# Spreading the adaptive blocks of a two-layer encoder trunk over the work behind them

## Chip, core and metric

The kernel runs on one core of a Trainium2 chip. The metric is the device time of one execution in microseconds (us); the times below are the median of three runs. Every number in a profile comes from one profiled execution.

## The reference

Two sequences of 512 tokens (width 1024) go through two layers and a last RMSNorm. A layer computes, in float32:

```
mod = silu(c) @ w_ada + b_ada                  # per sequence: 6 x 1024 values
sh1, sc1, gt1, sh2, sc2, gt2 = split(mod, 6)
hn = rmsnorm(x, g_mix) * (1 + sc1) + sh1
qkv = hn @ w_in                                # 2048 columns, three groups of heads
merged = [rmsnorm(windowed), rmsnorm(dense), rmsnorm(neighbourhood)]   # attention
x = x + gt1 * (merged @ w_out)
hn = rmsnorm(x, g_ffn) * (1 + sc2) + sh2
# expert choice: each of 16 experts takes its best 128 of the 1024 tokens
x = x + gt2 * scatter(gate * swiglu_expert(gather(hn)))
```

`w_ada` has 6144 columns: 24 MB a layer, for a product with two rows (one per sequence). The order of its columns is sh1, sc1, gt1, sh2, sc2, gt2, 1024 each.

## The kernel before, in words

All weights pass through a ring of six slots of 2 MB each (`RING`, `ring[j]`), loaded by SP (`load`, line 306) in the order of its queue, each load behind a wait for the slot's last reader. A weight of 2 MB is 1024 rows by 512 columns: `w_ada` has 12 such blocks a layer, `w_in` four (chunks 0 to 3), `w_out` two, an expert six. Each engine runs its own list of instructions in order. Semaphores alone tie the lists together.

**Adaptive stage** (`ada`: lines 717 to 731 on VectorE, 1125 to 1148 on TensorE). It stands at the head of each layer. For each of the 12 blocks TensorE multiplies the widened silu(c) with the block (line 1142: 8 products, into four strips of a bank), VectorE copies the bank (723), and TensorE turns the copy with four small products (1131), so that the values lie along partitions. Block n + 1 is multiplied ahead of the turn of block n. When all 12 are turned, VectorE adds the bias and folds the gains of the norms (727, 730) into the tile `mods`, which everything later in the layer reads.

**Mixing** (`attend`), once for each sequence of a layer. It begins with projections: four tiles of 128 tokens, each with four chunks of `w_in`. For a tile VectorE sums squares (743), POOL takes the power -1/2 (`powers`, line 370), VectorE scales (746), TensorE transposes (1167), ScalarE applies scale and shift from `mods` (474) and rounds a high half (482), VectorE the low half (754). Chunks 0 and 1 are plain float32 products (1192). Chunks 2 and 3 are made of three products of rounded halves (1188 to 1190); ScalarE writes the weight's high half into slots 4 and 5 (`in_high`, 488) and VectorE its low half in place (`in_low`, 762).

Then come the heads. `schedule` writes out 86 slots, and each engine walks through that one list: in slot k TensorE issues the scores of heads k and k + 1 (1267, even slots), values of an earlier pair (1284) and the transposes of head k - 2 (1297); VectorE finds the minimum (848, 864), ScalarE takes the exponential (565). Sixteen heads make a tile of queries. Beside them stand the side items, all through the one bank 7, with a count of filling and freeing it (`side_full`, `side_free`, numbered by `SIDE`): in slot 10 the router's shift (1338), then for each tile the merged heads, the output projection in quarters (1329 to 1331), the transposes for the router and its product. In slots 8 to 23 ScalarE and VectorE also split `w_out` (556, 276). For the first sequence of a layer the list ends with the first norms and projections of the next one.

**Routing** (`route`): softmax over the experts, eight rounds of finding the eight best on VectorE, a turn of the indices on TensorE (1378), then POOL gathers tokens (408) and TensorE transposes them (1389) for the first expert.

**Experts**: 24 pieces of products for each expert, in which ScalarE and VectorE split weights while TensorE multiplies; POOL gathers ahead and scatters results into x in HBM (423). After a layer's last scatter ScalarE loads x again (692).

**POOL's queue** begins with c, the constants, a wait for the fourth load of the ring and the copy of the second sequence into the residual in HBM (362), then `prepare` (375, 376) and `attend`, which holds the powers for all norms.

Of the kernel before, what the change touches and what calls it, by code (L numbers as in the profile page):

```python
# [20 lines left out]
TURNS = ADA // 512 // RING + SEQS + EXPERTS  # L21
# [14 lines left out]
R_BIAS, R_GMIX, R_GFFN, R_GGRP, R_SINK, R_GAIN, R_END = 0, 48, 56, 64, 72, 80, 464  # L36
# [26 lines left out]
AFTER += [(25 + 4 * half + quarter, f"out_{half}{quarter}") for half in range(2) for quarter in range(4)]  # L63
AFTER += [(33, "norm"), (34, "normed"), (34, "turn_0"), (35, "turn_1"), (36, "router_0"), (37, "router_1")]
# [20 lines left out]
def piece(n):  # L85

    if n < D_FIRST:
# [11 lines left out]
         ("gate_rows",), ("gate_copy",), ("shift",))  # L99


def schedule(s=SEQS - 1):

    out = []
    for k in range(SLOTS):
        out.append(("slot", k // 16, k))
        if k < len(START):
            out += [(name, 0, k) for name in START[k]]
        for i in range(TILES):
            out += [(name, i, k) for at, name in AFTER if 16 * i + at == k]  # L110
        if s + 1 < SEQS:
            out += [(name, 0, k) for at, name in NEXT if at == k]
    return out


SIDE_ITEMS = ("merged_0", "merged_1", "out_03", "out_13", "turn_0", "turn_1", "router_1")
SIDE = {("shift", 0): 1}
for _kind, _i, _k in schedule():
    if _kind in SIDE_ITEMS:
        SIDE[_kind, _i] = len(SIDE) + 1  # L120


def trunk(nc, x, c, w_ada, w_in, w_out, w_router, w_gate, w_up, w_down, g_final, consts, params, bias_rows, y):
# [3 lines left out]
    with ctx:  # L127
# [23 lines left out]
        rows_t = sb("rows_t", [P, R_END])  # L151
        sinks = rows_t[:, R_SINK:R_SINK + 8]
        gain_b = rows_t[:, R_GAIN:R_END].rearrange("p (h d) -> p h d", d=HD)
        mods = sb("mods", [P, M_END, SEQS])
# [35 lines left out]

        h_hi = [merged_hi, rounded("h_hi1", [P, KT, P], place["gate"])]
# [32 lines left out]
        layer_in = sem("layer_in")  # L224
# [71 lines left out]

        block = ctx.enter_context(nc.Block())
# [3 lines left out]
        def _(sp):  # L301
            gate_v, up_v, down_v = (w.rearrange("l e n p c -> (l e) n p c") for w in (w_gate, w_up, w_down))

            def load(j, src, at, n):

                sp.dma_start(ring[j][:, :, :].rearrange("p k f -> p (k f)"), src[at:at + 1, n, :, :].rearrange("o p c -> (o p) c"))\
                    .then_inc(slot_loaded[j], 16)

            for layer in range(LAYERS):
                for n in range(ADA // 512):  # L310
                    j = n % RING
                    if n >= RING:
                        sp.wait_ge(ada_mm, 12 * layer + n - RING + 1)
                    elif layer:
                        sp.wait_ge(piece_done, PIECES * (EXPERTS * layer - 1) + LAST_PIECE[j])
                    load(j, w_ada, layer, n)
                for s in range(SEQS):
                    it = layer * SEQS + s
                    for n in range(MIX_CHUNKS):
                        if s == 0:  # L320
                            sp.wait_ge(ada_mm, 12 * layer + RING + n + 1)
                        elif n < 2:
                            sp.wait_ge(proj_done, PROJ * it)
                        else:
                            sp.wait_ge(side_full, len(SIDE) * (it - 1) + SIDE["out_13", TILES - 1])
                        load(n, w_in, layer, n)
# [8 lines left out]
                    for n in range(2):  # L335
                        load(4 + n, w_out, layer, n)
                for e in range(EXPERTS):
                    q = layer * EXPERTS + e
                    for j, (w, n) in enumerate([(gate_v, 0), (up_v, 0), (gate_v, 1), (up_v, 1), (down_v, 0), (down_v, 1)]):
                        if e:  # L340
                            sp.wait_ge(piece_done, PIECES * (q - 1) + LAST_PIECE[j])
                        elif j == 2:
                            sp.wait_ge(side_full, len(SIDE) * it + SIDE["out_13", TILES - 1])
                        load(j, w, q, n)
# [8 lines left out]
        def _(pool):  # L353
# [19 lines left out]
            def prepare(layer):  # L373

                pool.dma_start(rows_t[:, :], params[layer:layer + 1, :, :].rearrange("o p c -> (o p) c")).then_inc(layer_in, 16)
# [3 lines left out]
            def attend(layer, s):  # L379
# [8 lines left out]
                for kind, i, k in schedule(s):  # L388
# [38 lines left out]

            for layer in range(LAYERS):
                prepare(layer)
# [3 lines left out]
                for e in range(TOKENS):  # L433
                    gather(layer, e)
                experts(layer)
# [9 lines left out]
        def _(act):  # L445
# [6 lines left out]
            act.wait_ge(slot_loaded[5], 16)  # L452
# [12 lines left out]
            def normed(layer, s, i):  # L465
# [3 lines left out]
                elif i and it:  # L469
                    act.wait_ge(side_full, len(SIDE) * (it - 1) + SIDE["out_13", TILES - 1])  # L470
                for k in range(KT):
                    if k % 4 == 0:
                        act.wait_ge(h_turned, 8 * it + 2 * i + k // 4 + 1)
                    ins = act.activation(tile_h[i][:, k, :], bank[k // 4][:, (k % 4) * P:(k % 4 + 1) * P],
                                         ACT.Identity, scale=mods[:, M_SC1 + k, s:s + 1],
                                         bias=mods[:, M_SH1 + k, s:s + 1])
# [7 lines left out]
            def in_high(layer, s, ch):  # L484

                act.wait_ge(slot_loaded[ch], (layer * TURNS + s) * 16 + 48)
# [3 lines left out]
            def attend(layer, s):  # L490
# [56 lines left out]
                for kind, i, k in schedule(s):  # L547
                    if kind == "slot":
                        if 0 <= k - SPLIT_FROM < 16:

                            half, kk = (k - SPLIT_FROM) // 8, (k - SPLIT_FROM) % 8
                            if kk == 0:
                                act.wait_ge(slot_loaded[4 + half], (layer * TURNS + s) * 16 + 48)
# [32 lines left out]
                    if kind in ("merged_0", "merged_1"):  # L586
                        half = int(kind[-1])
                        act.wait_ge(side_free, len(SIDE) * it + SIDE[kind, i])
                        if i:
                            act.wait_ge(side_full, len(SIDE) * it + SIDE["out_13", i - 1])  # L590
                        part_h = slice(4 * half, 4 * half + 4)
                        act.activation(merged_hi[:, part_h, :], hT[0][:, part_h, :], ACT.Copy).then_inc(merged_hi_ready, 1)
                    if kind in ("turn_0", "turn_1"):
                        half = int(kind[-1])
                        act.wait_ge(side_full, len(SIDE) * it + SIDE[kind, i])
# [975 lines left out]
```

## Time and profile before

| | us |
|---|---|
| median of 3 runs (2609.37 to 2609.77) | 2609.63 |
| the profiled execution | 2607.95 |
| its span, first to last instruction | 2606.1 |
| TensorE busy | 2366.2 (91%) |
| VectorE busy | 1634.3 (63%) |
| ScalarE busy | 1367.7 (52%) |
| shares of the chain that ended last | TensorE 81%, VectorE 8%, DMA 7% |
| loads of `w_ada`: 24 of 2 MB, median to landing | 23.3 |
| mean granted TensorE clock, share of full | 0.953 |

The busy times overlap. The chain follows the work that ended last back to what released it, so its shares say who set the time; they don't say what a shorter stage would be worth. An idle time in square brackets stands with the engine or transfer whose event ended it. The share of the clock is 1.0 at 2.4 GHz and 0.5 at 1.2 GHz, the two levels that are granted.

### The profile page before, as it was taken

What the parts mean: (1) busy time and instruction counts of PE and PEld (TensorE: products, weight loads), DVE (VectorE), ACT (ScalarE), POOL (GpSimd) and SP (SyncE); (2) the same over time, 40 slices, a digit from 0 to 9 for tenths busy, and PEclk for the clock granted to TensorE, in tenths of its full rate; (3) what the DMA queues carried; (4) which work ended last, traced back from release to release, by engine and by line L of the source; (5) the groups of instructions that cost most, each with busy time, mean ns of one, the idle gap of its engine ahead of it and who ended that gap; (6) DMA issues with size and microseconds to landing.
All of it is one profiled execution on the core that took longest, in us unless ns stands there. A gap on an engine that the chain in (4) does not pass through costs nothing.

```text
span 2606.1 us, 31907 instructions
## 1 busy us (share of the span) xinstructions
PE 2366.2 (91%) x11642; PEld 1659.5 (64%) x11642; DVE 1634.3 (63%) x2692; ACT 1367.7 (52%) x2525; POOL 225.1 (9%) x198
## 2 busy tenths in 40 slices
PE   5999889989499999999979988899986999999994
PEld 2556666656377777777736666665654777777773
DVE  1447645575477777787624565527646777777774
ACT  0326423353277777777513453325424777777773
POOL 0000000000001101111000000000000110111102
PEclk8899989999699999999979999899997999999997
DMA  9503121300489999999990301303016999999995
GB/s 404 222 1 130 50 79 63 130 17 25 172 311 368 379 370 385 374 368 380 358 414 18 130 26 40 126 1 130 33 40 257 360 377 372 377 381 368 379 361 188
DMA packets 54282, 583.86 MB, mean 224 GB/s; under 512 B 6094, under 2 KB 6094, under 8 KB 22864
## 3 DMA queue, kind: packets, MB, share of 16 engines
q1 hardware_dynamic: 36288, 514.87, 48.2%
q0 software_dynamic: 14384, 54.36, 7.0%
q10 hardware_dynamic: 3456, 12.58, 1.3%
q8 instruction: 96, 1.57, 0.2%
q14 instruction: 58, 0.48, 0.1%
HBM read 544.04 MB, written 39.85 MB: 224 GB/s over the span
## 4 chain that ended last, share of the span: by engine, by line
PE 81%; DVE 8%; DMA 7%; issue 2%; ACT 1%; POOL 1%; SPq 0%; POOLq 0%; ACTq 0%; DVEq 0%
PE bank L1408 9%; PE bank L1192 7%; PE bank L1416 7%; PE bank L1417 7%; PE bank L1418 7%; PE bank L1429 5%; PE bank L1430 5%; PE bank L1431 5%; DMA ring<-in_w_ada 4%; PE bank L1267 3%; PE bank L1284 3%; PE bank L1297 3%; PE bank L1329 3%; PE bank L1330 2%; PE bank L1331 2%
## 5 line engine op out<-in xcount | busy, mean ns | idle before, releaser
L1025 DVE TENSOR_TENSOR ring_r<-ring,w_hi 128x1024 fp32r<-128x1024 f32 x640 | 742.7, 1218 | 47.3 <-ACT w_hi L626 47.3
L626 ACT ACTIVATE w_hi<-ring 128x1024 fp32r<-128x1024 f32 x640 | 616.1, 1047 | 0.0
L1418 PE MATMUL bank<-w_hi,x_lo 128*128 128x512 f32 x768 | 302.1, 393 | 0.0
L565 ACT ACTIVATE pbuf<-pbuf,smin 128x256 f32<-128x256 f32 (+2 forms) x192 | 117.5, 612 | 260.8 <-DVE smin L848 249.8
L1408 PE MATMUL bank<-ring,hT 128*128 128x512 f32 x512 | 235.2, 603 | 3.5 <-issue 1.8
L1192 PE MATMUL bank<-ring,hT 128*128 128x512 f32 x512 | 226.5, 599 | 0.0
L1429 PE MATMUL bank<-w_hi,hid_hi 128*128 128x512 f32 x512 | 207.7, 406 | 0.0
L1430 PE MATMUL bank<-ring_r,hid_hi 128*128 128x512 f32 x512 | 201.3, 393 | 0.0
L1431 PE MATMUL bank<-w_hi,hid_lo 128*128 128x512 f32 x512 | 200.5, 392 | 0.0
L1192 PEld LDWEIGHTS bank<-ring,hT 128*128 128x128 f32 x512 | 97.1, 193 | 113.9 <-issue 113.8
L639 ACT ACTIVATE hT<-bank,mods 128x64 f32<-128x64 f32 x512 | 158.2, 427 | 20.2 <-PE bank L1389 20.2
L1418 PEld LDWEIGHTS bank<-w_hi,x_lo 128*128 128x128 f32 x768 | 145.0, 189 | 33.5
L1416 PE MATMUL bank<-w_hi,merged_hi 128*128 128x512 f32 x384 | 165.4, 431 | 0.0
L1416 PE MATMUL bank<-w_hi,x_hi 128*128 128x512 f32 x384 | 165.3, 431 | 0.0
L1408 PEld LDWEIGHTS bank<-ring,hT 128*128 128x128 f32 x512 | 98.7, 193 | 104.3 <-issue 97.1
L370 POOL TENSOR_TENSOR stat<-stat,neg_half 128x1 f32<-128x1 f32 (+2 forms) x88 | 68.4, 778 | 1042.7 <-DVE stat L928 511.8
L650 ACT ACTIVATE pbuf<-bank 128x512 f32<-128x512 f32 x64 | 38.4, 599 | 223.6 <-PE bank L1418 223.6
L1417 PE MATMUL bank<-ring_r,x_hi 128*128 128x512 f32 x384 | 151.2, 394 | 0.0
L1417 PE MATMUL bank<-ring_r,merged_hi 128*128 128x512 f32 x384 | 151.1, 393 | 0.0
L1267 PE MATMUL bank<-kT,qT 64*128 64x512 f32 (+2 forms) x512 | 124.0, 561 | 25.8 <-ACT pbuf L565 25.6
L1284 PEld LDWEIGHTS bank<-pbuf,V 128*64 128x64 f32 x1664 | 89.5, 136 | 89.3 <-issue 76.2
L1297 PE MATMUL bank<-con,pbuf 128*128 128x128 f32 x832 | 136.1, 283 | 0.0
(206 smaller groups left out, 4018.4 us busy)
## 6 DMA issues: line engine op xcount, KB each, us to landing
ring<-in_w_gate SPq DMA_DIRECT2D x64, 2048.0 KB, 11.0
ring<-in_w_up SPq DMA_DIRECT2D x64, 2048.0 KB, 10.8
ring<-in_w_down SPq DMA_DIRECT2D x64, 2048.0 KB, 9.6
ring<-in_w_ada SPq DMA_DIRECT2D x24, 2048.0 KB, 23.3
ring<-in_w_in SPq DMA_DIRECT2D x16, 2048.0 KB, 24.3
ring<-in_w_out SPq DMA_DIRECT2D x8, 2048.0 KB, 9.9
residual<-X POOLq DMA_DIRECT2D x16, 512.0 KB, 3.0
normed<-xn POOLq DMA_DIRECT2D x16, 512.0 KB, 3.1
```

The lines of the kernel that those rows point to most:

```text
L626: act.activation(w_hi[at % HI][:, :, :], ring[j][:, kk:kk + 2, :], ACT.Copy).then_inc(hi_ready, 1)
L1025: dve.tensor_tensor(ring_r[j][:, kk:kk + 2, :], ring[j][:, kk:kk + 2, :], full(w_hi[at % HI][:, :, :]), ALU.subtract).then_inc(lo_ready, 1)
L1192: ins = pe.matmul(out, tile_h[i][:, k, :], ring[ch][:, k, :], start=(k == 0), stop=(k == KT - 1))
L1267: pe.matmul(bank[v % 3][:, 0:nb * P], qT[rows, qp, i * P:(i + 1) * P], kT[rows, kp, lo * P:(lo + nb) * P], start=True, stop=True).then_inc ...
L1297: ins = pe.transpose(bank[3 + m % 2][:, b * P:(b + 1) * P], pbuf[:, m % 3, b * P:(b + 1) * P], ident)
L1408: ins = pe.matmul(out, hT[q % 2][:, k, :], ring[j][:, k, :], start=(k == 0), stop=False)
L1416: pe.matmul(out, hi, high, start=(k == 0), stop=False)
L1417: pe.matmul(out, hi, low, start=False, stop=False)
L1418: ins = pe.matmul(out, lo, high, start=False, stop=(k == KT - 1))
L1429: pe.matmul(out, hid_hi[:, k, :], high, start=(k == 0), stop=False)
L1430: pe.matmul(out, hid_hi[:, k, :], low, start=False, stop=False)
L1431: ins = pe.matmul(out, hid_lo[:, k, :], high, start=False, stop=(k == KT - 1))
```

## The change

The adaptive stage at the head of a layer goes. Its 24 blocks are computed in four places:

- Blocks 0 to 3 of the first layer (sh1, sc1) at the very start (`ada_first`), in slots 4, 5, 2 and 3 of the ring. Blocks 4 and 5 (gt1) in `ada_second`, which TensorE runs between chunks 1 and 2 of the first tile and VectorE after the first two norms.
- Blocks 6 to 11 of the first layer in the heads of its first sequence, blocks 0 to 6 of the second layer in those of its second sequence. They are side items `ada` and `ada_turn` in bank 7, in the slots of `STREAM`, all loaded one after another into slot 1 of the ring. VectorE copies bank 7 into slot 0.
- Blocks 7 to 11 of the second layer in the first layer's routing, four ahead of the turn of the indices and one behind it; ScalarE makes their copies (`stage_ada`).
- The second layer begins with its `w_in` loads, which SP issues as the last expert frees the slots.

The router's shift moves from slot 10 to slot 23 in all sequences. `mods` becomes one tile for each layer, and the bias columns get a tile of their own, loaded at the start. The loads of the next sequence's chunks 0 and 1, and of the first layer's first expert (slots 0 and 1 of the ring), wait for the end of the stream. POOL runs `prepare` for the second layer behind the first layer's first gathers. It issues the copy of the second sequence after the load of chunk 3 of `w_in`, ahead of the first `attend`.

```diff
+EARLY = 6
+SHIFT = 23
-         ("gate_rows",), ("gate_copy",), ("shift",))
+         ("gate_rows",), ("gate_copy", "silu"))
+STREAM = ((10, 12), (13, 15), (18, 20), (21, 23), (38, 39), (54, 55), (70, 71))
+STREAMED = ([(0, EARLY + g) for g in range(6)], [(1, g) for g in range(7)])
+ROUTED = [(1, n) for n in range(7, 12)]
...
+        for g, (multiply, turn) in enumerate(STREAM[:len(stream(it))]):
+            out += [("ada", g, k)] * (multiply == k) + [("ada_turn", g, k)] * (turn == k)
+        if k == SHIFT:
+            out.append(("shift", 0, k))
...
# SP
+                if layer == 0:
+                    for n, j in enumerate((4, 5, 2, 3)):
+                        load(j, w_ada, 0, n, ("ada", 0, n))
+                    for n in range(2):
+                        load(n, w_in, 0, n, ("in", 0, n))
+                    for n in range(4, EARLY):
+                        sp.wait_ge(ada_mm, n - 3)
+                        load(n, w_ada, 0, n, ("ada", 0, n))
+                    for n in range(2, MIX_CHUNKS):
+                        sp.wait_ge(ada_mm, n + 1)
+                        load(n, w_in, 0, n, ("in", 0, n))
+                else:
+                    for n in range(MIX_CHUNKS):
+                        sp.wait_ge(piece_done, PIECES * (EXPERTS * layer - 1) + LAST_PIECE[n])
+                        load(n, w_in, layer, n, ("in", layer * SEQS, n))
...
                     for n in range(2):
-                        load(4 + n, w_out, layer, n)
+                        load(4 + n, w_out, layer, n, ("out", it, n))
+                    for g, (at, n) in enumerate(stream(it)):
+                        if g:
+                            sp.wait_ge(side_full, SIDE[it, "ada", g - 1])
+                        load(1, w_ada, at, n, ("ada", at, n))
...
+                            if layer == 0:
+                                for r, (at, n_ada) in enumerate(ROUTED):
+                                    if r == 4:
+                                        sp.wait_ge(ada_mm, EARLY + 1)
+                                    load((4, 5, 2, 3, 4)[r], w_ada, at, n_ada, ("ada", at, n_ada))
+                        if e == 0 and layer == 0 and j >= 2:
+                            sp.wait_ge(ada_mm, EARLY + (3, 4, 5, 2)[j - 2])
...
# POOL
-            pool.wait_ge(slot_loaded[3], 16)
-            pool.dma_start(x_d[SEQ:SEQS * SEQ, :], x[SEQ:SEQS * SEQ, :]).then_inc(scattered, 16)
...
+            prepare(0)
+            pool.wait_ge(*arrived(("in", 0, 3)))
+            pool.dma_start(x_d[SEQ:SEQS * SEQ, :], x[SEQ:SEQS * SEQ, :]).then_inc(scattered, 16)
             for layer in range(LAYERS):
-                prepare(layer)
                 for s in range(SEQS):
                     attend(layer, s)
                 pool.wait_ge(idx_ready, layer + 1)
                 for e in range(TOKENS):
                     gather(layer, e)
+                if layer + 1 < LAYERS:
+                    prepare(layer + 1)
                 experts(layer)
...
# ScalarE, attend
-                    act.wait_ge(mods_ready, layer + 1)
+                    act.wait_ge(mods_ready, 12 if layer else 1)
                     normed(layer, s, 0)
                     normed(layer, s, 1)
-                    act.wait_ge(ada_mm, 12 * layer + 12)
+                    act.wait_ge(ada_mm, EARLY)
                     in_high(layer, s, 2)
                     in_high(layer, s, 3)
...
# VectorE
+            def ada_second():
+                for n in range(4, EARLY):
+                    copy_ada(n)
+                dve.wait_ge(ada_turned, EARLY)
+                shifted(0, 4, 2, bank[6][:, 32:48])
...
                     norm(layer, s, 0)
                     norm(layer, s, 1)
                     lower(layer, s, 0)
+                    if layer == 0:
+                        ada_second()
...
+                    if kind == "ada":
+                        dve.wait_ge(side_full, SIDE[it, kind, i])
+                        dve.tensor_copy(staged[i % 2], bank[7][:, :]).then_inc(side_free, 1)
+                    if kind == "ada_turn":
+                        dve.wait_ge(side_full, SIDE[it, kind, i])
+                        shifted(*stream(it)[i], 1, bank[7][:, 0:8], SIDE[it, kind, i])
...
# TensorE
                     for ch in chunks(i):
+                        if layer == s == i == 0 and ch == 2:
+                            ada_second()
...
+                    if kind == "ada":
+                        if i == 0:
+                            pe.wait_ge(silu_spread, it + 2)
+                            pe.wait_ge(gate_ready, gates[0])
+                        side_turn(i)
+                        pe.wait_ge(*arrived(("ada", *stream(it)[i])))
+                        multiply_ada(bank[7], 1).then_inc(side_full, 1)
+                        side += 1
+                    if kind == "ada_turn":
+                        side_turn(i)
+                        turn_ada(bank[7][:, 0:8], staged[i % 2]).then_inc(side_full, 1)
+                        side += 1
...
# TensorE, route
                 spread_gate(2)
+                if layer == 0:
+                    ada_routed(0, 4)
+                    ada_routed(1, 5)
+                    ada_routed_turn(0)
+                    ada_routed(2, 2)
+                    ada_routed_turn(1)
+                    ada_routed(3, 3)
+                    ada_routed_turn(2)
+                    ada_routed_turn(3)
                 pe.wait_ge(route_ready, layer + 1)
```

## Rows read from the trace of the kernel before

**Rows 1.** Chain of waits of the whole span: start us, us, what.
```profile
46.41 30.74 DMA ring<-in_w_ada
...
1313.31 30.24 DMA ring<-in_w_ada
```

**Rows 2.** Busy us by stretch: length, PE, PEld, DVE, ACT, POOL, clock, DMA, GB/s.
```profile
55.00:75.00 20.00, 17.05 (x84) 7.14 (x72) 2.07 (x3) 0.00 (x0) 0.00 (x0) 0.50 1.01 425
...
205.00:385.00 180.00, 159.11 (x1106) 113.01 (x1103) 112.35 (x264) 81.20 (x202) 12.41 (x21) 0.95 0.17 69
...
222.00:240.00 18.00, 13.99 (x123) 9.07 (x124) 17.69 (x46) 14.31 (x37) 0.70 (x1) 0.98 0.01 1
```

**Rows 3.** Timeline, layer 0 start: start us, us, engine, line, operation, tiles, count.
```profile
25.72 0.53 POOL L362 DMA_DIRECT2D residual<-in_x  x1 [22.62 <-DMA ring<-in_w_ada]
...
27.92 1.05 PE L1131 MATMUL bank<-con,pbuf 128*128 128x2 f32 x8
...
30.76 1.05 PE L1131 MATMUL bank<-con,pbuf 128*128 128x2 f32 x8
...
82.89 0.57 POOL L370 TENSOR_TENSOR stat<-stat,neg_half 128x1 f32<-128x1 f32 x1 [55.15 <-DVE stat L743]
...
89.44 15.43 PE L1192 MATMUL bank<-ring,hT 128*128 128x512 f32 x32
...
90.24 1.22 DVE L743 CUSTOM_DVE_ANT_0 xn<-X 128x1024 f32<-128x1024 f32 x1
...
94.31 9.17 DVE L762 TENSOR_TENSOR ring_r<-ring,ring_r 128x1024 fp32r<-128x1024 f32 x8 [0.17 <-ACT ring_r L488]
...
104.31 0.80 PE L1188 MATMUL bank<-ring_r,h_hi 128*128 128x512 f32 x1
```

**Rows 4.** Timeline, start of layer 1, then X read at the end.
```profile
1301.29 1.55 POOL L423 DMA_INDIRECT residual<-xn,idx_t  x1 [28.81 <-DVE xn L1056]
...
1315.49 1.77 ACTq L692 DMA_DIRECT2D X<-residual  x4
...
1354.86 1.22 DVE L743 CUSTOM_DVE_ANT_0 pbuf<-X 128x1024 f32<-128x1024 f32 x1
...
2586.08 1.06 ACT L700 ACTIVATE ring<-X 128x1024 f32<-128x1024 f32 x1 [20.76 <-issue]
```

**Rows 5.** Chain of waits, last scatter of the kernel.
```profile
2575.25 6.17 DMA residual<-xn,idx_t
```

**Rows 6.** Line 306, the one load (w_out) issued from 198.5 to 198.9 us.
```profile
DMA to landing us min/median/max: 7.7/7.7/7.7
```

**Rows 7.** Line 306, the loads issued from 199.4 to 199.8 us.
```profile
L306 SPq DMA_DIRECT2D ring<-in_w_in x1: 429/429/429, 199.6 to 199.6; - x1
...
DMA to landing us min/median/max: 13.1/15.3/17.5
```

**Rows 8.** Timeline of TensorE, slots 10 to 24 of the first heads.
```profile
211.94 1.86 PE L1338 MATMUL bank<-router_w,mods 128*128 128x16 f32 x16
...
213.64 0.64 PE L1297 MATMUL bank<-con,pbuf 128*128 128x128 f32 x4
...
217.78 1.13 PE L1267 MATMUL bank<-kT,qT 64*128 64x512 f32 x4
...
222.47 0.92 PE L1267 MATMUL bank<-kT,qT 64*128 64x384 f32 x4 [1.51 <-ACT pbuf L565]
...
230.02 0.92 PE L1267 MATMUL bank<-kT,qT 64*128 64x384 f32 x4 [0.86 <-ACT pbuf L565]
...
237.32 1.13 PE L1267 MATMUL bank<-kT,qT 64*128 64x512 f32 x4 [1.69 <-ACT pbuf L565]
```

**Rows 9.** Timeline, routing of layer 0.
```profile
705.11 0.37 PE L1378 MATMUL bank<-con,pbuf 64*128 64x64 f32 x1 [10.88 <-DVE pbuf L1010]
...
707.31 1.18 POOL L408 DMA_INDIRECT X<-normed,idx_t  x1 [26.00 <-DVE idx_t L1018]
...
711.78 1.97 PE L1389 MATMUL bank<-con,X 128*128 128x128 f32 x8 [6.31 <-DMA X<-normed,idx_t]
```

More of the change, by code:

```diff
@@ L151, in trunk @@
         rows_t = sb("rows_t", [P, R_END])
+        cols_t = sb("cols_t", [P, LAYERS, R_COLS])
         sinks = rows_t[:, R_SINK:R_SINK + 8]
         gain_b = rows_t[:, R_GAIN:R_END].rearrange("p (h d) -> p h d", d=HD)
-        mods = sb("mods", [P, M_END, SEQS])
+        mods_of = [sb(f"mods{layer}", [P, M_END, SEQS]) for layer in range(LAYERS)]
         gate = sb("gate", [P, D])
@@ L309, in _ @@
             for layer in range(LAYERS):
[L310 to L316, printed above, removed]
+                if layer == 0:
[13 more added lines that the diff above has]
+                        load(n, w_in, layer, n, ("in", layer * SEQS, n))
                 for s in range(SEQS):
                     it = layer * SEQS + s
[L319 to L326, printed above, removed]
+                    if s:
+                        for n in range(MIX_CHUNKS):
+                            if n >= 2:
+                                sp.wait_ge(side_full, SIDE[it - 1, "out_13", TILES - 1])
+                            elif stream(it - 1):
+                                sp.wait_ge(side_full, SIDE[it - 1, "ada_turn" if n == 0 else "ada", len(stream(it - 1)) - 1])
+                            else:
+                                sp.wait_ge(proj_done, PROJ * it)
+                            load(n, w_in, layer, n, ("in", it, n))
                     if it:
@@ L552, in attend @@
                             if kk == 0:
-                                act.wait_ge(slot_loaded[4 + half], (layer * TURNS + s) * 16 + 48)
+                                act.wait_ge(*arrived(("out", it, half)))
                             if k == SPLIT_FROM:
@@ new lines, in shifted @@
+            def shifted(layer, first, count, src, read=None):
+                at = slice(4 * first, 4 * first + 4 * count)
+                out = mods_of[layer][:, at, :]
+                gains = [(sc, g) for sc, g in ((M_SC1, R_GMIX), (M_SC2, R_GFFN)) if at.start < sc + 8 and sc < at.stop]
+                ins = dve.tensor_tensor(out, src.rearrange("p (m s) -> p m s", s=SEQS),
+                                        bc(cols_t[:, layer, R_BIAS + at.start:R_BIAS + at.stop], SEQS), ALU.add)
+                if read is not None:
+                    ins.then_inc(side_free, 1)
+                    dve.wait_ge(side_free, read)
+                for sc, g in gains:
+                    if read is None:
+                        chain.add(ins)
+                    lo, hi = max(at.start, sc), min(at.stop, sc + 8)
+                    out = mods_of[layer][:, lo:hi, :]
+                    ins = dve.scalar_tensor_tensor(out=out, in0=out, scalar=1.0,
+                                                   in1=bc(cols_t[:, layer, g + lo - sc:g + hi - sc], SEQS), op0=ALU.add, op1=ALU.mult)
+                if read is not None and not gains:
+                    dve.sem_inc(mods_ready, 1)
+                else:
+                    ins.then_inc(mods_ready, 1)
@@ new lines, in copy_ada, with ada_first @@
+            def copy_ada(n):
+                dve.wait_ge(ada_mm, n + 1)
+                if n >= 2:
+                    dve.wait_ge(ada_turned, n - 1)
+                dve.tensor_copy(early[n % 2], bank[4 + n % 2][:, :]).then_inc(ada_copied, 1)
+            def ada_first():
+                widen_silu()
+                for n in range(4):
+                    copy_ada(n)
+                dve.wait_ge(cols_in, 16 * LAYERS)
+                dve.wait_ge(ada_turned, 4)
+                shifted(0, 0, 4, bank[6][:, 0:32])
@@ new lines, in multiply_ada, with turn_ada @@
+            def multiply_ada(out, j):
+                for k in range(KT):
+                    strip = slice(STRIP * (k % 4), STRIP * (k % 4) + STRIP)
+                    ins = pe.matmul(out[strip, :], silu_wide[:, k, :], ring[j][:, k, :], start=(k < 4), stop=(k >= 4))
+                return ins
+            def turn_ada(out, src):
+                for m in range(4):
+                    ins = pe.matmul(out[:, SEQS * m:SEQS * m + SEQS], src[:, m * P:(m + 1) * P], pick, start=True, stop=True)
+                return ins
@@ L1464, in _ @@
                 route(layer)
+                if layer == 0:
+                    ada_routed(4, 4)
+                    ada_routed_turn(4)
                 turn_xe(layer * EXPERTS, 0)
```

225 lines of the change are left out of this document (133 added, 92 removed).

## The prediction

> **What bounds the kernel now.** I first followed the chain of waits. Twice it runs through loads of adaptive blocks: 30.74 us in a row before 77.2 us and 30.24 us before 1343.6 us [rows 1]. These are the two stretches that the change wants to empty. Next come the stages, because the blocks go into the heads. Over the heads of the first sequence TensorE is busy 159.11 of 180 us, so 20.9 us are free. In a stretch early in them, though, VectorE is busy 17.69 of 18 us while TensorE has gaps [rows 2]. So the receiving place has little room. Then I read the instructions at the start, one load alone, the second layer's start, slots 10 to 24 of the heads and the routing, each on the engine that ends a wait there.
>
> **Start of the first layer.** Taken at face value the gain is large: four blocks instead of twelve stand ahead of the norms. One block costs TensorE 2.84 us (turns of successive blocks at 27.92 and 30.76), so the fourth would be turned by 33.6 us [rows 3]. But POOL's queue is changed too. POOL now waits for the load of w_in chunk 3, issues the copy of x, and only then enters attend, where it computes the reciprocal roots that every norm needs. Before, it waited for the fourth load of the ring, over at 25.72 us [rows 3]. Chunk 3 of w_in is the tenth load. At 425 GB/s [rows 2] one of 2 MB takes 4.9 us; six more after the fourth and 2 MB of x beside them take 34.5 us, so POOL goes on at about 60.2 us, and after its 0.53 us issue at 60.8. From POOL's root to the first projection it was 82.89 to 89.44, 6.55 us [rows 3]: the projection starts at 67.4 instead of 89.44.
>
> Most of these 22 us are lost again. Chunks 0 and 1 of tile 0 take 14.9 us (89.44 to 104.31), until 82.2. Only then does TensorE multiply blocks 4 and 5 (2 x 2.84 us, until 87.9), since they stand ahead of chunk 2 in its queue. ScalarE may not split chunks 2 and 3 before, because the high halves overwrite those blocks' slots. VectorE stands in its copies of these blocks; behind them are the third norm, the lower half of tile 1 and the split of chunk 2. From the third norm to the split's start it is 90.24 to 94.31, and the first half of the split's 9.17 us follows: 8.7 us that lay beside chunks 0 and 1 and now don't [rows 3]. Chunk 2 starts at 87.9 + 0.3 + 8.7 = 96.9 instead of 104.31. After 9 us without work I count 2 us for the lower clock. This start gains 5 us (bounds 2 and 9, from chunk 3 landing 3 us later or the clock staying up and the load landing 2 us earlier).
>
> **Start of the second layer.** Here no block is left. What decides is the chain of x: the last scatter, its landing, the load of X, the norm. Before, the scatter was issued at 1301.29 and X was asked for at 1315.49, 14.2 us later, beside adaptive loads [rows 4]. At the kernel's end, with nothing beside it, a scatter took 6.2 us, and ScalarE read X 4.6 us after that landing [rows 4, 5]. Now only the bias load runs beside it, so I take 8 us, and 3.5 us for X (before it was read it may have lain ready). The norm starts at 1312.8 instead of 1354.86 [rows 4]; the way from there to the projection is unchanged. Gain 42 us (bounds 36 and 45). The w_in loads, now first in SP's queue, have landed by then.
>
> **Slots 10 to 24 of the heads, first layer.** SP issues the first block behind the two w_out loads; the load in that place lands 17.5 us after its issue at 199.6, so at 217.1 [rows 7]. TensorE reaches it at 211.94, where the shift starts now [rows 8]: 5.2 us stall. The next one can be asked for only when the slot is free again. A load alone lands after 7.7 us [rows 6], but between blocks 1 and 2 there are slots 11 to 13 (213.64 to 217.78, 4.1 us), a turn of 1.0 and 0.3 for VectorE's copy: stall 2.4 us. Between blocks 3 and 4 there are again three slots, an estimated 4.8 us in all with the turn: stall 3.0. Between 2 and 3 five slots hide the load. From 213.64 to slot 24 at 237.32 TensorE has 23.7 us less three waits shown (1.51, 0.86, 1.69), so 19.6 us of work [rows 8], to which come four blocks (11.4), the moved shift with VectorE's answer (1.9 + 0.9), and 1 for VectorE's copies in its tight queue. The waits are absorbed. Sum: 217.1 + 19.6 + 11.4 + 2.8 + 1 + 5.4 = 257.3. The stalls also take the clock: it was at its lower level, 1.2 GHz, for the whole of 55 to 75 us, although TensorE worked 17 of these 20 us, with short waits between multiplies and turns [rows 2]. I add 5 us for the multiplies and slots behind the three stalls (bounds 0, and 16 if half of these 33 us of work ran at half rate). Slot 24 starts at 262 instead of 237, +25 us, in each of the two sequences.
>
> The Trainium skill (DMA: Bandwidth & Descriptors, Anatomy of one DMA) fits a copy by 2.0 us plus its bytes at 436 GB/s. By that a load alone would take 6.8 us, not the 7.7 of the row, and four stalls would be 0.9 us shorter each, 3.6 us in all. I keep the row.
>
> **Later blocks.** Blocks 5 and 6 (slots 38 and 54) cost 2.84 each less a short wait, 2.5; the seventh of the second sequence (slot 70) about 2, since TensorE often waits there. With 2 x 2.5 and 7 the heads lose 50 + 12 = 62 us. Bounds: without any stall or clock loss and with all 20.9 us per sequence absorbed, 13 x 2.84 - 41.8 is below nothing, so 0; with 36.9 for the blocks, 21.2 for stalls, 20 for the clock, 6 for VectorE's answers and copies and nothing absorbed, 84. I stay in the upper half because the stalls are landing times, which nothing shortens. The loads that now stand behind the stream in SP's queue (chunks 0 and 1 of the second sequence, two of the first expert) can go from slot 55 or 71 on and are read in slot 81 or after the routing, so I count nothing for them. In the second layer only the shift moves (slot 10 to 23), into a wait of 1.69 us [rows 8]: 1 us gained in each sequence, -2.
>
> **Routing of the first layer.** Four multiplies and turns stand in TensorE's queue ahead of the turn of the indices, where TensorE waited 10.88 us [rows 9]: 11.4 us, +2 us by loads and copies. Behind it the gather of X took from 707.31 to 711.78 with an empty bus; now a fifth block and four expert loads run beside it, +5 us (bounds 0 and 10). Together +7.
>
> **Sum.** -5 - 42 + 62 - 2 + 7 = +20 us against the profiled execution's 2607.95, so 2628. The median of the runs shown, 2609.63, is 1.7 above it: 2629.6, and I take 2629.
>
> **Rivals.** (a) The other side: the heads absorb the blocks. VectorE, not TensorE, is the bound where TensorE waits [rows 2], and 20.9 us per sequence are free. If all of it is used, the heads cost 36.9 for 13 blocks + 21.2 for stalls - 41.8 = 16, and the time is 2609.63 - 5 - 42 + 16 - 2 + 7 = 2584. It decides below a price of 42 us. Against it: VectorE gets copies too and stands behind each stalled multiply, and free time after slot 24 is far from the stalls. Chance 0.10. (b) The start gains what it seems to: POOL isn't held, so after 0.6 us of VectorE's sums (an estimate) the norm starts at 34.2, its pass of 1.22 us brings POOL in at some 35.6, the projection 6.55 us later at 42.2 [rows 3], and with 1 us of waiting for x all up to chunk 2 comes 24 us earlier than I count: 2605. For it stands that the blocks it needs are there; against it SP's order, in which chunk 3 is the tenth load. Chance 0.06. (c) The clock stays low from the first stall to slot 24, 16 us per sequence instead of 5: 2651. For it speaks 55 to 75 us [rows 2]; against it, slots of dense work lie between the stalls. Chance 0.13. (d) The second layer's chain is not shortened to 8 us, because the scatter takes its old 14.2 us: 2635, inside my range.
>
> **How the numbers follow.** My forecast has 0.71 with a range of its own from 2615 to 2643; (a) 0.10, (b) 0.06, (c) 0.13. The range 2606 to 2650 leaves out (a), half of (c) and half of (b), together 0.20. 0.2% is 5.2 us, about what a measurement can tell from no change. Faster takes (a) and half of (b): 0.13. Same takes the rest of (b) and 0.06 of the forecast, whose lower bounds reach there: 0.09. Slower 0.78.
>
> **What would show it.** POOL's first root after 60 us, waiting for a load of w_in; the first projection near 67 and chunk 2 near 97 us; the first norm of layer two some 12 us after the last scatter's issue instead of 53.6; before the first three or four multiplies in the heads, waits for DMA of about 5, 2 and 3 us; VectorE waiting in the copies; the gather landing 9 us after its issue. I am wrong if the heads of the first layer grow by less than 42 us, or if POOL's first root comes by 40 us.

## The result, and the profile after

The changed kernel takes 2631.43 us (median of four runs, 2625.13 to 2633.61), the kernel before 2609.5: ratio 1.0081, 95% interval 1.0063 to 1.0098. It is 22 us slower; 2629 was predicted. The profiled execution is the shortest of the four, span 2623.3 us, so its trace shows only 17 us of them; what sets its executions apart is taken up with the last experiments.

The first layer's start is the place to look first, since the change was to empty it. Timelines of the changed kernel (start us, us, engine, line, operation, tiles, count, idle time before and what ended it), POOL first, then VectorE and TensorE:

```profile
62.59 0.54 POOL L490 DMA_DIRECT2D residual<-in_x  x1 [56.67 <-DMA ring<-in_w_in]
63.23 0.58 POOL L430 TENSOR_TENSOR stat<-stat,neg_half 128x1 f32<-128x1 f32 x1
...
33.13 1.22 DVE L854 CUSTOM_DVE_ANT_0 pbuf<-X 128x1024 f32<-128x1024 f32 x1
...
63.84 0.75 DVE L857 TENSOR_SCALAR pbuf<-X,stat 128x1024 f32<-128x1024 f32 x1 [29.49 <-POOL stat L430]
...
69.73 15.14 PE L1342 MATMUL bank<-ring,hT 128*128 128x512 f32 x32
84.80 3.64 PE L1257 MATMUL bank<-ring,h_lo_half 128*32 128x512 f32 x32
...
98.89 0.80 PE L1338 MATMUL bank<-ring_r,h_hi 128*128 128x512 f32 x1 [8.57 <-DVE ring_r L873]
```

VectorE has the first norm's variance at 34.3 us and then stands for 29.49 us: POOL, which computes the root, sits in a wait for w_in for 56.67 us. The first projection comes at 69.73 instead of 89.44 [rows 3], but blocks 4 and 5 follow it, and chunk 2 starts at 98.89 instead of 104.31. Of 20 us gained, 5 are left there, and 3.8 by the first product of tile 3, since the products behind chunk 2's start run at the lower clock (0.51 from 98.89 to 103.00 us).

In the heads, TensorE's blocks (line 1257) and the shift (1503) in slots 10 to 24 of the first sequence, and the loads in the chain of waits of both sequences:

```profile
213.55 3.64 PE L1257 MATMUL bank<-ring,h_lo_half 128*32 128x512 f32 x16 [5.25 <-DMA ring<-in_w_ada]
...
224.96 2.84 PE L1257 MATMUL bank<-ring,h_lo_half 128*32 128x512 f32 x16 [1.94 <-DMA ring<-in_w_ada]
...
238.03 1.92 PE L1257 MATMUL bank<-ring,h_lo_half 128*32 128x512 f32 x16
...
247.79 3.64 PE L1257 MATMUL bank<-ring,h_lo_half 128*32 128x512 f32 x16 [3.00 <-DMA ring<-in_w_ada]
...
256.83 1.93 PE L1503 MATMUL bank<-router_w,mods 128*128 128x16 f32 x16 [1.34 <-DVE mods L817]
```

```profile
195.78 17.64 DMA ring<-in_w_ada
217.24 7.58 DMA ring<-in_w_ada
240.02 7.63 DMA ring<-in_w_ada
...
521.85 16.42 DMA ring<-in_w_ada
542.10 7.73 DMA ring<-in_w_ada
565.04 7.65 DMA ring<-in_w_ada
```

Blocks 1, 2 and 4 wait for their landing, block 3 does not. A multiply of 16 instructions takes 1.92 us where the granted clock is 1.00 (block 3); right behind a wait it takes 3.64 at 0.50 (blocks 1 and 4) and 2.84 at 0.66 (block 2, at the lower level for a part of it). The later loads, which run alone, take 7.58 to 7.73 us. The one of [rows 6], 7.7 us, was not quite alone: SP issued three more within 2 us of it. (The Trainium skill, DMA: Bandwidth & Descriptors, Anatomy of one DMA, gives its fit for DMAs that GpSimd issues. Taken for these loads, which SP issues, it makes an estimate of 6.8 us; the measurement decides.) They begin only when the block ahead of them has left the single slot, which is why they stand in the chain.

Where the second layer starts, the chain of waits is now:

```profile
1366.94 9.46 DMA residual<-xn,idx_t
1376.48 3.29 DMA X<-residual
1379.78 1.23 DVE pbuf L854
```

From the scatter's issue to the norm it is 12.84 us, where it was 53.6 [rows 4]. And in the routing the turn of the indices, the gather and the first tokens' turn:

```profile
763.22 0.27 PE L1552 MATMUL bank<-con,pbuf 64*128 64x64 f32 x1
...
765.34 1.18 POOL L468 DMA_INDIRECT X<-normed,idx_t  x1 [28.86 <-DVE idx_t L1145]
...
777.30 1.97 PE L1563 MATMUL bank<-con,X 128*128 128x128 f32 x8 [10.18 <-DMA X<-normed,idx_t]
```

The gather takes 12.0 us from issue to use; it was 4.5 [rows 9].

The times at which TensorE reaches the same work in the two profiled executions give the account by stage (us, after less before; the start of layer 0 ends with tile 3's first product, and the routing with the turn of the first tokens): start of layer 0 -3.8, its heads +25.8 and +33.0, routing +10.4, start of layer 1 -40.7, heads of layer 1 -7.9, the rest +0.2; sum +17.

### The profile page after: what moved, and what is told of

It reads as the page before. It is cut to its first block, busy times and chain, and to the rows that moved or that the text cites. A ratio compares the mean times of both kernels' runs of the same rounds, so it can differ in the third digit from the quotient of the medians.

```text
span 2623.3 us, 31927 instructions
## 1 busy us (share of the span) xinstructions
PE 2358.0 (90%) x11642; PEld 1653.3 (63%) x11642; DVE 1633.5 (62%) x2705; ACT 1372.2 (52%) x2530; POOL 225.3 (9%) x200
## 4 chain that ended last, share of the span: by engine, by line
PE 81%; DMA 8%; DVE 6%; issue 2%; ACT 2%; POOL 1%; ACTq 0%; POOLq 0%; SPq 0%; DVEq 0%
PE bank L1582 9%; PE bank L1342 7%; PE bank L1591 7%; PE bank L1592 7%; PE bank L1590 7%; PE bank L1604 5%; PE bank L1603 5%; PE bank L1605 4%; PE bank L1418 3%; PE bank L1435 3%; PE bank L1448 3%; PE bank L1480 3%; DMA ring<-in_w_ada 2%; PE bank L1481 2%; PE bank L1482 2%; PE bank L1338 2%
## 5 line engine op out<-in xcount | busy, mean ns | idle before, releaser
L430 POOL TENSOR_TENSOR stat<-stat,neg_half 128x1 f32<-128x1 f32 (+2 forms) x88 | 67.4, 767 | 1025.1 <-DVE stat L1054 562.0
```

## Experiments

Eleven kernels were timed, each beside the kernel before (medians 2609.2 to 2609.3 us). Ratios are to it, with their 95% intervals; differences in us are of medians.

**POOL's hold.** The copy goes behind the third norm's root, into POOL's part of the first heads:

```diff
-            pool.wait_ge(*arrived(("in", 0, 3)))
-            pool.dma_start(x_d[SEQ:SEQS * SEQ, :], ...)
...
+                    if it == 0 and i == 2:
+                        pool.wait_ge(*arrived(("in", 0, 3)))
+                        pool.dma_start(x_d[SEQ:SEQS * SEQ, :], ...)
```

> The changed kernel, but POOL's wait for chunk 3 of w_in and its copy of x stand behind the third norm's root instead of ahead of the first. Theory: POOL holds the start. Then the first root comes at about 35 us instead of 63.2, the first projection at about 42 instead of 69.7, chunk 2 at 71 to 75 instead of 98.8, and all behind it moves by as much: about 2606 us (2602 to 2610) against 2631.4 of the changed kernel. Rival: the start waits for its loads in any case (chunk 2 lands, is split and the order of blocks 4 and 5 stays): at most 8 us earlier, 2623 or more.

Measured 2602.06 us, ratio 0.9970 (0.9959 to 0.9981); its twelve executions lie between 2594.6 and 2609.4. Its timeline, POOL and TensorE:

```profile
33.67 0.57 POOL L430 TENSOR_TENSOR stat<-stat,neg_half 128x1 f32<-128x1 f32 x1 [27.74 <-DVE stat L855]
...
62.84 0.90 POOL L447 DMA_DIRECT2D residual<-in_x  x1
...
55.35 3.64 PE L1258 MATMUL bank<-ring,h_lo_half 128*32 128x512 f32 x32
...
69.43 0.80 PE L1339 MATMUL bank<-ring_r,h_hi 128*128 128x512 f32 x1 [8.56 <-DVE ring_r L874]
```

The copy is issued at the same time as before the edit, the root 29.6 us earlier, chunk 2 29.5 us earlier, and the end 29 us earlier. Moving one wait in POOL's queue turns the change from 0.8% slower to 0.3% faster.

**The order behind it.** The edit above, and TensorE's and VectorE's order:

```diff
-                        if layer == s == i == 0 and ch == 2:
+                        if layer == s == i == 0 and ch == 1:
                             ada_second()
...
+                        norm(layer, s, 2)
                         ada_second()
```

> POOL's copy moved as in the run before (2602.1 us), and also blocks 4 and 5 multiplied between chunks 0 and 1 of tile 0 instead of behind them, with the third norm ahead of their copies on VectorE. Theory: after POOL's hold the next thing late is the order of the split: ScalarE started it at 59.1 us, 0.1 us behind the turn of block 5, and VectorE at 64.8, behind the copies and the third norm, though chunk 2 had landed at 57.7. Chunk 2 of tile 0 then starts at 64 instead of 69.4, and the time is 2597 (2594 to 2600). Rival: TensorE stands still for block 5, which lands at 52.8, and the start stays bound by landing: 2601 or more.

Measured 2592.7 us, 0.9944 (0.9930 to 0.9957): 9 us less than without it (7 by the ratios, whose intervals leave it 2 to 11), where 5 were expected. ScalarE, VectorE and TensorE:

```profile
57.35 3.90 ACT L553 ACTIVATE ring_r<-ring 128x1024 fp32r<-128x1024 f32 x4 [12.68 <-DMA ring<-in_w_in]
...
58.44 4.63 DVE L874 TENSOR_TENSOR ring_r<-ring,ring_r 128x1024 fp32r<-128x1024 f32 x4 [0.81 <-ACT ring_r L553]
...
52.41 1.92 PE L1259 MATMUL bank<-ring,h_lo_half 128*32 128x512 f32 x16 [1.07 <-DMA ring<-in_w_ada]
...
63.12 0.50 PE L1340 MATMUL bank<-ring_r,h_hi 128*128 128x512 f32 x1
```

The split now waits for its load and for nothing else. Chunk 2 starts 6.3 us earlier, and without the 8.56 us gap; its first product takes 0.50 us, where behind the gap it took 0.80, and the ones that follow take 0.40 instead of 0.63. By tile 1's first product the two profiled executions are 8.1 us apart (82.7 and 90.8), so the clock makes 1.8 of it; the last 1 us is within the scatter of the times.

**The heads without their loads**, then **without the blocks**, then **with two slots**.

```diff
-                        load(1, w_ada, at, n, ("ada", at, n))
...
-                        pe.wait_ge(*arrived(("ada", *stream(it)[i])))
```

> The changed kernel without the thirteen loads of the blocks in the heads and without the waits for them: TensorE multiplies whatever lies in slot 1, so layer-0 and layer-1 modulation values come from the wrong weights. Every multiply, turn, copy and their order stay. Theory: the waits for landing (5.3, 1.9, 3.0 us in the first sequence, as much in the second) and the low clock behind them are half of what the heads lost: 20 to 30 us less, about 2607 (2601 to 2612). Rival: the multiplies and VectorE's answers are the cost and the waits lie beside other waits: at most 6 us less, 2625 or more.

Measured 2604.60 us, 0.9978 (0.9969 to 0.9986): 27 us less than the changed kernel. TensorE at the same blocks:

```profile
207.20 1.92 PE L1253 MATMUL bank<-ring,h_lo_half 128*32 128x512 f32 x16
...
214.51 1.92 PE L1253 MATMUL bank<-ring,h_lo_half 128*32 128x512 f32 x16
...
226.62 1.93 PE L1253 MATMUL bank<-ring,h_lo_half 128*32 128x512 f32 x16
...
233.30 1.92 PE L1253 MATMUL bank<-ring,h_lo_half 128*32 128x512 f32 x16
```

No wait and no 3.64. From TensorE's arrival at the first block (start less wait) to the fifth block in slot 38 it takes 79.83 us here and 92.68 in the changed kernel (208.30 to 300.98): 12.85 us, of which the three waits are 10.19, so 2.7 are left. In the second sequence it is 11.68 with 9.43 of waits. What is left is the clock less what other waits give back: over these stretches TensorE is busy 78.43 us with the loads and 73.34 without, 5.1 more for the same products (4.2 in the second sequence), while its other idle time is 2.4 us shorter (1.9).

```diff
-STREAMED = ([(0, EARLY + g) for g in range(6)], [(1, g) for g in range(7)])
+STREAMED = ([], [])
...
+                dve.memset(mods_of[0][:, M_SH2:M_END, :], 1.0)
+                dve.memset(mods_of[1][:, 0:28, :], 1.0)
```

> The changed kernel without the thirteen blocks of the heads: their loads, multiplies, turns and copies are left out, and the modulation values that they would give are ones. Everything else stays. Set beside the kernel without the loads alone (2604.6 us), it gives the price of the work itself. Theory: nothing of it is absorbed, thirteen blocks cost 13 x 2.84 = 37 us and VectorE's share a little more: 2567 (2562 to 2572). Rival: the 20.9 us per sequence in which TensorE is idle take most of it: 2585 to 2600.

Measured 2566.48 us, 0.9832 (0.9820 to 0.9845): 38.1 us below the kernel without loads, 2.93 us for each of the thirteen blocks. TensorE's free time takes little of it. In the profiled executions, which are 41 us apart, it is idle for 51.3 of 550.7 us without the loads and for 55.4 of 509.0 without the blocks (heads of both sequences, from tile 3's first product to the turn of the router's values). So 4 us of idle time go, while busy time grows by 45.8 us and not by the 36.9 of the blocks: the granted clock is 0.94 with them and 0.96 without.

```diff
-        staged = [ring[0][:, 0, :], ring[0][:, 1, :]]
+        staged = [ring[1][:, 0, :], ring[0][:, 0, :]]
...
+                    for g, (at, n) in enumerate(stream(it)[:2]):
+                        sp.wait_ge(proj_done, PROJ * it + projected(TILES - 1, 1 - g))
+                        load(1 - g, w_ada, at, n, ("ada", at, n))
...
-                        if g:
-                            sp.wait_ge(side_full, SIDE[it, "ada", g - 1])
-                        load(1, w_ada, at, n, ("ada", at, n))
+                        if g >= 2:
+                            sp.wait_ge(side_full, SIDE[it, "ada_turn", g - 2])
+                            load(1 - g % 2, w_ada, at, n, ("ada", at, n))
...
-                        multiply_ada(bank[7], 1).then_inc(side_full, 1)
+                        multiply_ada(bank[7], 1 - i % 2).then_inc(side_full, 1)
```

> The changed kernel with two ring slots for the stream instead of one: blocks alternate between slots 1 and 0, each is staged in its own slot, and the first two are asked for as soon as tile 3's chunks 1 and 0 are projected, ahead of the w_out loads. All loads, multiplies, turns and copies stay. Theory: the heads' loss beyond the multiplies is the one slot, which lets no load start before the block ahead of it is multiplied; then no multiply waits for DMA and the time comes to that of the kernel without these loads (2604.6 us): 2602 to 2612. Rival: the loads cost by sharing the bus with w_out and w_in (later landings, w_out's split late), whatever the slots: 2618 or more.

Measured 2604.35 us, 0.9980 (0.9970 to 0.9990): the time without loads, with all loads. TensorE:

```profile
209.53 1.92 PE L1264 MATMUL bank<-ring,h_lo_half 128*32 128x512 f32 x16
216.84 1.92 PE L1264 MATMUL bank<-ring,h_lo_half 128*32 128x512 f32 x16
228.95 1.92 PE L1264 MATMUL bank<-ring,h_lo_half 128*32 128x512 f32 x16
235.63 1.92 PE L1264 MATMUL bank<-ring,h_lo_half 128*32 128x512 f32 x16
243.32 2.35 PE L1510 MATMUL bank<-router_w,mods 128*128 128x16 f32 x16 [2.52 <-DVE mods L824]
```

The distances from block to block are those without loads (7.3, 12.1, 6.7 us). So the 27 us were not the bus. The edit changes two things, though, the number of slots and the place of the first two loads, now ahead of `w_out`. Of the 19.6 us of waits in both sequences, 9.3 stood ahead of the first blocks, which waited behind `w_out`, and 10.3 ahead of the second and fourth, which waited for the one slot. One slot with an early first load was not run. What is late next is the shift, which waits 2.5 us for VectorE's values of the fourth block.

**The routing.** First without the loads of the five blocks, then with all loads, but the last three expert loads held:

```diff
-                                    load((4, 5, 2, 3, 4)[r], w_ada, at, n_ada, ("ada", at, n_ada))
...
-                        if e == 0 and layer == 0 and j >= 2:
-                            sp.wait_ge(ada_mm, EARLY + (3, 4, 5, 2)[j - 2])
...
-                multiply_ada(bank[4 + r % 2], j).then_inc(ada_mm, 1)
+                    ins = pe.matmul(bank[4 + r % 2][strip, :], silu_wide[:, k, :], con[:, C_ROPE:C_ROPE + 512], ...)
```

> The changed kernel without the five loads of blocks in the routing; TensorE multiplies a constant table in their place (part of layer 1's modulation is wrong), in the same number and order, and the first expert's four later loads go as early as in the kernel before. Theory: the gather of the first tokens took 11.9 us because block and expert loads ran beside it; now it lands 4 to 5 us after its issue and the first expert starts 7 to 9 us earlier: about 2623 (2620 to 2626). Rival: the routing's loss is the four multiplies and turns ahead of the turn of the indices: at most 3 us less, 2628 or more.

```diff
                             sp.wait_ge(ada_mm, EARLY + (3, 4, 5, 2)[j - 2])
+                            if j == 3:
+                                sp.wait_ge(gathered[0], 16)
```

> The changed kernel, but the last three loads of the first expert are asked for only when the first gather has landed. Theory: of the routing's loss the gather's 11.9 us (4.3 us where no load ran beside it) is the larger part; with only the fifth block and one load beside it the gather lands 4 to 6 us earlier and the end comes as much earlier: 2626 (2623 to 2629). Rival: the held loads are late for the expert's second half and give the gain back: 2630 or more.

Without the block loads 2625.47 us, 1.0057 (1.0039 to 1.0076); with three loads held 2622.18, 1.0055 (1.0042 to 1.0069). The timeline of the second:

```profile
766.83 1.18 POOL L470 DMA_INDIRECT X<-normed,idx_t  x1 [28.88 <-DVE idx_t L1147]
...
771.45 1.97 PE L1565 MATMUL bank<-con,X 128*128 128x128 f32 x8 [2.84 <-DMA X<-normed,idx_t]
```

Issue to use is 4.6 us (4.4 without the block loads), 7.3 less than in the changed kernel. The times fall by 6 and 9 us; their ratios agree, so I read them as one effect, of 4 to 7 us by the ratios. The held loads give nothing back that these runs can tell.

**The shift by itself**, in the kernel before:

```diff
-         ("gate_rows",), ("gate_copy",), ("shift",))
+         ("gate_rows",), ("gate_copy",))
...
+        if k == 23:
+            out.append(("shift", 0, k))
```

> The kernel before, with nothing changed but the shift, which moves from slot 10 to slot 23 of every sequence's heads, behind a wait for the side bank. My prediction priced this at 1 us gained per sequence: 4 us less in all, 2605.5. In the trace of the changed kernel the second layer's heads were 7.9 us shorter, though nothing else changes there. Theory: that is the moved shift, 4 us per sequence, so 12 to 16 us less here, 2594 to 2598. Rival: it is something else (a lower clock in one run and not in the other), and the shift brings 0 to 4 us: 2605 to 2610.

Measured 2603.03 us, 0.9974 (0.9965 to 0.9984): 4 to 9 us less. My 4 is at the edge of this, the theory's 12 to 16 far out. **The same kernel again** helps to read it:

> The changed kernel itself once more, for a second profile and more times, since its executions lay 8.5 us apart. Theory: the executions differ by stretches of the lower clock, each of which costs some 3.5 us of TensorE's busy time in a stage that is otherwise the same (in the profiles so far the second layer's heads took 580, 584 or 588 us, with TensorE busy 507, 511 or 516): median 2626 to 2633, and this profile's heads of the second layer at one of these three lengths. Rival: the landing of the blocks differs: then the heads of the first layer differ and those of the second don't.

Measured 2631.07 us, 1.0072 (1.0060 to 1.0084). The ten times of the changed kernel lie at 2624 to 2625 (three) and 2631 to 2634 (seven). The heads of the second layer, from tile 1's projection to the first tokens' turn, are the same work in nearly all kernels here. Windows of that stage, one kernel each (length; busy PE, PEld, DVE, ACT, POOL with counts; clock, DMA share, GB/s), before, the shift moved, the changed kernel, and POOL's copy moved:

```profile
1397.39:1985.08 587.69, 511.82 (x2959) 346.70 (x2957) 323.52 (x822) 226.94 (x543) 37.46 (x53) 0.95 0.18 73
```

```profile
1396.37:1980.28 583.91, 510.81 (x2959) 345.95 (x2957) 323.34 (x822) 226.37 (x543) 37.45 (x53) 0.95 0.18 73
```

```profile
1421.85:2002.02 580.17, 507.51 (x2960) 342.85 (x2958) 323.02 (x822) 226.42 (x543) 37.47 (x53) 0.96 0.19 74
```

```profile
1392.23:1979.94 587.71, 516.16 (x2959) 350.39 (x2957) 323.25 (x822) 226.69 (x543) 37.58 (x53) 0.94 0.18 73
```

The last two have the same program and data in this stage, and differ by 7.5 us, with TensorE's busy time 8.7 us longer at a mean clock of 0.94 instead of 0.96. In the first two TensorE's busy time differs by 1.0, the length by 3.8. So the moved shift is worth 2.8 to 3.8 us in two sequences, and about half of the changed kernel's -7.9 is low clock that this execution did not have. The second profile of the changed kernel has 580.6 us there and is 4.6 us later by the seventh block of the first layer's second sequence. Most of it lies from the sixth block of the first sequence (slot 54) to the second's tile 1, in the first profile and in the second:

```profile
345.00:446.35 101.35, 87.29 (x458) 61.35 (x447) 57.33 (x114) 36.87 (x81) 8.39 (x14) 0.95 0.34 133
```

```profile
344.40:449.60 105.20, 90.59 (x459) 64.29 (x452) 57.45 (x114) 37.08 (x81) 8.59 (x14) 0.90 0.32 128
```

TensorE's busy time takes 3.3 of the 3.9 us. Another 1.3 us is the second sequence's first block, which waits 5.31 us instead of 4.03: the rival has a share too. What decides whether the clock falls in such a stretch was not found. The loads aren't needed for the spread: the executions without them still lie 9.9 us apart (eleven). Those without blocks lie 2.2 us apart, but five are too few to put it down to the blocks.

**All together.** POOL's copy, the order, two slots and the held loads; then the fourth block also turned one slot earlier:

> All four edits in one kernel: POOL's copy moved, blocks 4 and 5 between chunks 0 and 1, two slots for the stream, three expert loads held until the first gather has landed. Theory: the parts lie in different stages and add: 2631.4 - 29 (POOL) - 5 (order) - 25 (two slots) - 4 (gather) = 2568 (2562 to 2576). Rival: shorter stages expose the loads behind them and half of the sum is lost: 2585 to 2600.

> The kernel with all four edits (2563.7 us), and the fourth block turned in slot 22 instead of 23, ahead of the shift by one slot. In its profile TensorE waits 2.5 and 2.3 us at the shift of the first layer's two sequences, for the fourth block's values from VectorE. Theory: these waits go, 3 to 5 us less: 2560. Rival: the turn then waits for VectorE's copy of the multiply one slot earlier, and nothing is won: 2563 to 2566.

```diff
-STREAM = ((10, 12), (13, 15), (18, 20), (21, 23), (38, 39), (54, 55), (70, 71))
+STREAM = ((10, 12), (13, 15), (18, 20), (21, 22), (38, 39), (54, 55), (70, 71))
```

Measured 2563.71 us, 0.9829 (0.9816 to 0.9843), and 2555.37, 0.9789 (0.9777 to 0.9802). For the first 2568 were expected. Taken off the changed kernel's ratio, the four parts as measured give 0.982, which is within the interval; by medians they would give 2557 us, so up to 7 us of them may be lost. The shift's wait went from 2.26 us to 0.35 in the second sequence (each line from its own kernel):

```profile
521.04 3.57 PE L1514 MATMUL bank<-router_w,mods 128*128 128x16 f32 x16 [2.26 <-issue]
```

```profile
517.43 1.93 PE L1514 MATMUL bank<-router_w,mods 128*128 128x16 f32 x16 [0.35 <-issue]
```

and the shift itself runs at the full clock (1.93 us instead of 3.57). From the fourth block's start to the shift's end that is 3.2 us in this sequence and 2.8 in the first; 8 were measured, and where the last 2 come from stays open: its five times spread from 2552 to 2563, and the profiled one is the longest of them. This kernel beats the one before by 2.1% (2.0 to 2.2).

## Why the prediction was right

**Start of layer 0, -5 forecast, -3.8 found.** Each time in it holds within 3 us: root 63.2 (60.8), projection 69.7 (67.4), chunk 2 98.9 (96.9); behind it 1.6 us go to the clock, where 2 were forecast. That the queue of POOL is the cause is shown by the copy's move. Rival (b) was priced at 24 us and was worth 29: the projection, held, came 2.3 us later than forecast, and free it came at 40.2, 3 us earlier than (b) had it with its wait for x.

**Heads of layer 0, +62 forecast, +58.8 found.** The waits were 5.25, 1.94 and 3.00 for 5.2, 2.4 and 3.0. The clock's 5 us per sequence fit TensorE's busy time (5.1 and 4.2 us more), but in the length only 2.7 and 2.3 are seen, since other waits give the rest back. In the second profile of this kernel the first sequence has 1.3 us more busy time and nothing of it in the length (91.21 us, with 11.68 of waits, against 79.83), so this term differs by execution. In slots 10 to 24 products run slowly only right behind a wait: some 6 us after its end at the latest they have their full-clock length again (for instance 1.09 us for 16 at 219.62). Rival (c), 16 us per sequence, falls by this count. The blocks cost 2.93 us each. Together that is 38 for the blocks and 24.5 for waits and clock, less 3 to 4 for the moved shift, whose price in this layer lies in this term. Rival (a), in which idle time absorbs them, falls: it needed 41.8 us of TensorE's idle time to be used, and some 4 were. As I read it, that time is TensorE's waits for VectorE between slots that depend on each other, and a block put into such a chain lengthens it, since VectorE's next operation waits for TensorE too; no run separates this from another cause.

**Routing, +7 forecast, +10.4 found.** The turn of the indices came 3 us later (2 forecast). The gather is the term that was too small: +7.5 us, not +5. I counted the fifth block and the expert loads as sharing the bus with it; keeping them from it in two ways brought it back to 4.4 and 4.6 us.

**Start of layer 1, -42 forecast, -40.7 found.** Scatter 9.46 (8), X 3.29 (3.5). Rival (d), 14.2 us for the scatter, falls.

**Moved shift, -2 forecast, -7.9 found.** The move was worth 1.4 to 1.9 us per sequence instead of 1; the rest is clock, which the same stage lacks or has from kernel to kernel. With -3.8 for this term the five make +21; the medians differ by 22 and the forecast's sum was +20. That the sum lands so near is in part luck: the five terms miss by 1.2, -3.2, 3.4, 1.3 and -1.8 us, and these cancel.

## What to carry to other kernels

A load or copy moved down one queue holds everything behind it there, however small: look for the first thing that another engine needs from that queue, and put it ahead of the wait. A stream through one buffer pays at each step the part of the landing that the work in between doesn't cover, and a late first load pays at its head; here a second buffer with an earlier first load hid both. But idle time of an engine is not room for work: thirteen blocks of 2.84 us cost 38 us here, a part of it by the clock, though TensorE had been idle 20.9 us of 180 in the first sequence's heads; why the idle time stayed is not shown. When a profile is compared over hundreds of microseconds, first look at a stage that the change doesn't touch: here it differed by 7.5 us by itself.

## What the runs showed of the hardware

- Ten executions of one kernel lay in two groups 7 us apart. In the traces, the same stage took 580, 584 or 588 us, with TensorE busy 507 to 516 us at a mean granted clock of 0.96 to 0.94.
- Behind a gap of 8.56 us the first product took 0.80 us and the next eight 0.63, where without the gap they took 0.50 and 0.40; closing it moved the first of them 6.3 us and the next tile 8.1.
- A gather that took 4.4 us from issue to use with the DMA engines busy for a share of 0.53 took 12.0 us at a share of 1.00, with 2 MB loads in flight.
